# Products of constants on TensorE at four stage ends and at the first wait for pages

**Profiler page.** The page is one execution under the profiler, slowest core; times in us unless marked ns, Lnnn a source line. Parts: engine busy times, 40 slices in busy tenths (PEclk is TensorE's granted clock), DMA queues, the critical chain, the costliest instruction groups (busy, mean ns, idle before and its releaser), DMA issues. The chain is left out here.

```text
span 717.9 us, 12310 instructions; the slowest of 8 cores (705.1 to 717.9 us)
## 1 busy us (share of the span) xinstructions
PE 644.0 (90%) x5006; PEld 518.8 (72%) x5006; DVE 330.0 (46%) x671; ACT 213.3 (30%) x426; POOL 161.0 (22%) x200
## 2 busy tenths in 40 slices
PE   2999998979499999999999999999986999998794
PEld 2899997557378788788887778878773576766572
DVE  3655545940434254535454245454235222331895
ACT  4234462410412312333223331323121222331441
POOL 0055100103313214423333341442110000000441
PEclk9999998867577888999999999999997999999898
DMA  7776725707633244324634435441029910000731
GB/s 217 208 269 206 271 90 158 260 32 114 206 112 108 95 146 141 122 87 136 219 106 148 126 121 162 153 156 33 21 75 280 311 49 1 0 1 0 226 127 59
DMA packets 41852, 96.04 MB, mean 134 GB/s; under 512 B 7362, under 2 KB 23490, under 8 KB 39236
## 3 DMA queue, kind: packets, MB, share of 16 engines
q1 hardware_dynamic: 38212, 74.28, 33.4%
q0 software_dynamic: 3584, 20.97, 8.5%
HBM read 85.26 MB, written 9.98 MB: 133 GB/s over the span
## 5 line engine op out<-in xcount | busy, mean ns | idle before, releaser
L170 PE MATMUL kv_ps<-kv_weights_high,first_xh 128*128 128x512 f32 (+1 forms) x192 | 74.9, 390 | 1.9 <-PEq L100 1.9
L170 PE MATMUL kv_ps<-kv_weights_high,kv_xh 128*128 128x512 f32 (+1 forms) x192 | 75.6, 394 | 0.0
L172 PE MATMUL kv_ps<-kv_weights_high,kv_xl 128*128 128x512 f32 (+1 forms) x192 | 73.4, 382 | 0.0
L171 PE MATMUL kv_ps<-kv_weights_low,kv_xh 128*128 128x512 f32 (+1 forms) x192 | 73.1, 381 | 0.0
L172 PE MATMUL kv_ps<-kv_weights_high,first_xl 128*128 128x512 f32 (+1 forms) x192 | 72.9, 380 | 0.0
L171 PE MATMUL kv_ps<-kv_weights_low,first_xh 128*128 128x512 f32 (+1 forms) x192 | 72.9, 380 | 0.0
L170 PE MATMUL op_ps<-op_xh,op_wh 128*128 128x258 f32 x184 | 57.2, 311 | 15.2 <-DVE op_xl L365 13.8
L172 PE MATMUL op_ps<-op_xh,op_wl 128*128 128x258 f32 x184 | 53.7, 292 | 0.0
L171 PE MATMUL op_ps<-op_xl,op_wh 128*128 128x258 f32 x184 | 53.6, 291 | 0.0
L352 DVE TENSOR_TENSOR op_wl<-op_raw,op_wh 128x1024 fp32r<-128x1024 f32 x23 | 29.0, 1261 | 47.3 <-ACT op_wh L288 47.2
L170 PEld LDWEIGHTS op_ps<-op_xh,op_wh 128*128 128x128 f32 x184 | 36.6, 199 | 15.8 <-issue 13.8
(11 more groups left out here) (329 smaller groups left out, 1312.3 us busy)
## 6 DMA issues: line engine op xcount, KB each, us to landing
op_raw<-w_tiles SPq DMA_DIRECT2D x23, 512.0 KB, 5.0
first_rows<-x_rows SPq DMA_DIRECT2D x16, 512.0 KB
qm_raw<-w_kv SPq DMA_DIRECT2D x16, 336.0 KB, 4.5
mg_w_rest<-w_out SPq DMA_DIRECT2D x9, 512.0 KB, 10.3
mid_w_mem<-w_mem SPq DMA_DIRECT2D x8, 512.0 KB, 6.1
first_xr<-x_t SPq DMA_DIRECT2D x8, 512.0 KB, 4.9
kv_xr<-x_t SPq DMA_DIRECT2D x8, 512.0 KB, 5.4
late_high<-s_keys SPq DMA_DIRECT2D x8, 384.0 KB, 8.1
```

The source lines that it names most:

```text
L170: pe.matmul(out, high_w, high_x, start=start, stop=False)
L171: pe.matmul(out, high_w, low_x, start=False, stop=False)
L172: return pe.matmul(out, low_w, high_x, start=False, stop=stop)
```

**Old kernel.**

- median of three runs: 718.45 us (717.96 to 779.23)
- profiled execution, its own time: 719.75 us
- its span on the slowest core: 717.9 us
- spans of the 8 cores: 705.1 to 717.9 us
- TensorE busy: 644.0 us (90%)
- VectorE busy: 330.0 us (46%)
- mean granted clock, by core: 0.913 to 0.924

**Reference program.**

```python
z = rms_norm(h, norm_g) @ w_in
rq, rk, rv, cq, ckv, kpe, mq, gate = _split_cols(z, IN_SIZES)
...
ret_o, ret_state = retention(rq, rk, rv, state0)
mla_lat = mla_prompt(q_lat, q_pe, ckv, kpe)        # for the sample: over 128 pages of 128 cached rows
mem_o = mem_attend(mq, mk, mv)
...
cat = jnp.concatenate([ret, mla, mem_o], axis=-1) * jax.nn.silu(gate)
return h + cat @ w_out
```

**Change tried.** TensorE gets products of the constant tile with itself, written to a bank that holds nothing needed at that point: 11 at the end of the first stage, 8 at the end of the second, 24 before the first scores of cached pages, 14 at the end of the keys stage and 18 at the end of attention. Two of them also get a wait for the bank to be read.

```diff
+def hold_busy(pe, keep, bank, times):
+    for _ in range(times):
+        pe.matmul(bank[:, 0:P], keep.ones[:, :], keep.ones[:, :], start=True, stop=True)
...
                 pe.wait_ge(ql_ok, 2 * HEADS)
+                hold_busy(pe, keep, ps[:, 6, :], 11)
...
                 mm.then_inc(low_ps, 1)
+                hold_busy(pe, keep, ps[:, 0, :], 8)
...
                 def scores(g):
+                    if g == 0:
+                        hold_busy(pe, keep, ps_s, 24)
                     pe.wait_ge(turn_ok, g + 1)
...
                     if s < BLOCKS:
                         product(s, p)
+                pe.wait_ge(k_ok, BLOCKS)
+                hold_busy(pe, keep, ps_k, 14)
...
                 up(1)
+                pe.wait_ge(ch_ok, len(SLOT))
+                hold_busy(pe, keep, ps[:, 0, :], 18)
```

**Effect.** Run time went up by 0.6%.

The kernel takes 723.06 us (median of 15 runs, 720.94 to 725.75) against 718.48 us before (15 runs). The ratio is 1.006, with a 95% interval of 1.0037 to 1.0083: slower by 4.3 us, clear of the noise and small. The ratios in this document leave out executions in a slower state of the chip (one of the kernel before took 779.23 us), so they differ a little from those of the medians.

The account below looks back on a forecast made before the run. The prediction took the all-engine barriers at the stage ends to bound the kernel: about 8 us of later barriers, less 2 us given back for the clock, gave 724.5 us, between 717 and 731.

Parts of the forecast that it names:

- 3.3 us here: End of attention: 18 products keep TensorE busy until about 667.7 us, so the barrier moves by about 3.3 us.
- the eleven products after the first projection: End of the first stage: these products end about 1 us late at the barrier.
- the eight before the keys stage: End of the second stage: eight products at the half clock, 3.5 us, move the barrier by about 2.5 to 3.
- the fourteen behind the keys stage: End of the keys stage: TensorE's clock has probably fallen, and the products end about 1.5 us late.
- about 8 us, all on the path: Four stage ends: the barrier delays total about 8 us, all lost, as every engine waits at these barriers.
- the clock falls again in most places: Behind the products: barrier tail, transposes and splits leave TensorE idle 2 to 5 us, so its clock falls again.
- The products at the first pages: Before the first scores of pages: 24 products fit into the 11.4 us wait and cost nothing.
- 2 us of clock: After the filled gaps: the amount given back for TensorE's clock, with no gain in the last stage; 2 us.

**Why the prediction was right in the sum and wrong in two of its steps.**

**The main cause: barriers that wait for the constants.** The change makes the kernel 4.3 us slower, 1.006 times, because the products at the stage ends end later than everything else that the barrier waits for. At the end of attention VectorE is done at 665.74 us, TensorE multiplies constants until 669.0, and the merge stage starts at 670.08, 4.3 us behind VectorE in place of 1.08. With these 18 products alone taken out the ratio to the kernel before fell from 1.006 to 0.9991, and with 14 of them put behind the barrier, into a wait of TensorE's own, to 0.9979. The forecast had 3.3 us here, and the stretch from the first scores of attention to the merge stage grew by 3.33.

**The other barriers, as terms.** The forecast said that the eleven products after the first projection come about 1 us late: 0.94. It had 2.5 to 3 us for the eight before the keys stage: 2.99. For the fourteen behind the keys stage it had 1.5 us late: 1.97, with the products mostly at the half clock (5.90 us for 14 on core 1, 4.65 to 6.08 on the eight cores). Together these four terms are 9.2 us where the forecast had about 8; its own terms add up to 8.3 to 8.8.

**Wrong: "about 8 us, all on the path".** The barrier before the keys stage comes 3 us later, but behind it lies the wait for tables, rows and gathered pages, and that wait became shorter, 24.6 us in place of 28.1. With that barrier delayed 2.4 us by GpSimd alone, and no products of constants at all, the wait fell to 25.4 us and the kernel took 0.9998 times the time of before (0.9973 to 1.0024; 2.4 us on the path would be 1.0033). From VectorE's last copy, ahead of this barrier, to the first scores of pages it was 29.5 us before, 28.9 after the change and 29.1 with GpSimd's delay. A barrier's delay had been put down as a loss without asking what the next stage waits for first. Here that is GpSimd's wait for four tables, behind which it issues the first gather of pages: 11.4 us from the barrier to that gather before, 9.3 after the change.

**Wrong: "the clock falls again in most places".** It was at the half level at the start of the merge stage on all eight cores, but at the start of the keys stage on three only, where before it was on all. It held at the first barrier (1.00 from 112 to 115 us on all eight cores, before 0.50 to 0.64), at the first pages (0.81 on seven cores, before 0.50 on all) and at the start of attention. At the first barrier no gain followed: stage two took 37.8 us to VectorE's last operation on its weights, before 37.2. At the start of attention one did. The timelines of TensorE there, first of the kernel before (core 5), then after (core 1):

```profile
544.36 0.37 PE L1839 MATMUL at_ps<-keep_ident,keep_low 128*1 128x128 f32 x1 [4.55 <-PEq L100]
544.66 3.57 PE L1842 MATMUL at_ps<-late_low,keep_z_s 128*1 128x256 f32 x8
548.17 1.40 PE L1846 MATMUL at_ps<-at_diagonal,keep_ones 128*128 128x128 f32 x8
549.41 1.88 PE L1735 MATMUL at_ps<-late_high,keep_q_lat 128*128 128x512 f32 x4
```

```profile
547.54 0.27 PE L1851 MATMUL at_ps<-keep_ident,keep_low 128*1 128x128 f32 x1 [1.02 <-PEq L100]
547.74 1.89 PE L1854 MATMUL at_ps<-late_low,keep_z_s 128*1 128x256 f32 x8
549.56 1.16 PE L1858 MATMUL at_ps<-at_diagonal,keep_ones 128*128 128x128 f32 x8
550.55 1.88 PE L1747 MATMUL at_ps<-late_high,keep_q_lat 128*128 128x512 f32 x4
```

After 1.02 us of idleness in place of 4.55 the four products with 256 columns take 1.89 us and not 3.57, the full clock and not the half, and the first scores come 3.05 us into the stage on every core, before 4.40 to 5.71. The same 3.05 us stand in all four profiled kernels with these fourteen products, and means of 4.9 to 5.2 in the three without. That gives back 1.85 us, nearly all of the 1.97 that the fourteen products cost there. Where TensorE first has to wait for other engines' work behind the barrier the forecast was right: in the merge stage it idled 4.38 us behind its constants and its first products ran at 0.50 as before.

The Trainium skill, "TensorE: Matmul & The Clock Gate", section "Loop structure matters more than you think", says that a long wait for a transfer between products lets the clock fall to half. The kernel before agrees: 0.50 from 180 to 186 us, in its wait of 11.4 us for the first pages.

**Not foreseen: the tail of stage two at the half clock.** Behind the first barrier, over which the clock had held, the products of the memory ended earlier: on core 1 at 147.7 us, and the next work came at 152.0. In between the clock fell, and the chain of tiny products that closes the stage ran at the half clock from its start. Core 1 after, stretches before and in that tail; the last row is core 5 of the kernel before, in its tail:

```profile
146.00:150.00 4.00, 1.68 (x4) 0.37 (x2) 4.00 (x6) 2.67 (x4) 0.00 (x0) 0.81 0.22 87
150.00:156.00 6.00, 3.98 (x19) 3.98 (x19) 1.96 (x3) 0.00 (x0) 0.00 (x0) 0.51 0.12 44
```

```profile
150.00:156.00 6.00, 4.25 (x28) 4.09 (x29) 1.68 (x10) 0.00 (x0) 0.54 (x1) 0.64 0.10 37
```

The tail took 11.0 us on average and not 10.0; with the first two sets taken out it was 9.95. That the change costs this microsecond is not shown: in two kernels that keep the first two sets and differ only at the end of attention the tail took 10.0 and 10.5 us.

**The products at the first pages cost nothing that can be measured**, as forecast, and gained nothing: alone they gave a ratio of 0.9989 (0.9954 to 1.0025). In the whole change they end less than 2 us before the pages come on six of the eight cores, and the first scores with the transposes behind them go at the held clock (0.81, before 0.50):

```profile
185.53 6.57 PE L178 MATMUL kv_ps<-keep_ones 128*128 128x128 f32 x48
193.76 1.52 PE L1297 MATMUL kv_ps<-kv_turned,keep_q 128*32 128x64 f32 x80 [1.66 <-DVE kv_turned L1170]
195.22 0.75 PE L1258 MATMUL kv_ps<-keep_ident,kv_k 128*128 128x128 f32 x4
```

Before, the same scores took 2.36 us. On the other two cores the products did not fit into the wait: the turned rows lay ready 2.3 and 0.9 us before TensorE came to the scores.

**The sum.** The forecast was 8 us of loss less 2 us of clock, 724.5 us. Measured were 9.2 us at the barriers and 1.0 in the tail, less 3.6 in the transfers' wait and 1.9 at the start of attention; the rest is within what the cores differ by. Loss and return were both larger than forecast, and the time came out 1.4 us below it. That it came so close is luck in part: the larger share of the return came from a wait that the forecast did not have.

**What to carry to other kernels.**

Filling TensorE's gap at a stage end is only free up to the moment when the last other engine ends: size the filling against that engine and not against TensorE's own gap, or put it behind the barrier, in front of TensorE's first wait there. Its clock gives something back where TensorE is the first to work in the next stage (1.85 us at the start of attention, where the barrier came 1.97 us later) and next to nothing where it waits for other engines first. A delay before a stage that begins with transfers can vanish in their wait, so ask what that stage waits for before counting the delay.

**What the runs showed of the hardware.**

The granted clock of the keys stage, 0.81, lies between the half and the full level, and the products show it. The kernel after on core 1, products of 512 columns at that clock, and the stretch that they lie in:

```profile
196.32 0.43 PE L172 MATMUL kv_ps<-kv_weights_high,kv_xl 128*128 128x512 f32 x1
196.58 0.43 PE L170 MATMUL kv_ps<-kv_weights_high,kv_xh 128*128 128x512 f32 x1
196.85 0.43 PE L171 MATMUL kv_ps<-kv_weights_low,kv_xh 128*128 128x512 f32 x1
```

```profile
196.00:198.00 2.00, 2.00 (x9) 1.64 (x9) 0.80 (x6) 1.98 (x2) 0.70 (x2) 0.81 0.00 0
```

They start 0.26 us apart. In the same execution such products start 0.43 us apart at 0.50, in the merge stage, and 0.23 at 1.00, at the end of the keys stage, so this is a third pace. The Trainium skill, "TensorE: Matmul & The Clock Gate", section "Seeing it yourself", names a clock of 13/16 (81.2%) as a third state beside the half and the full one. The granted 0.81 of this row agrees; what sets it no run here shows.

The wait for the first pages, 28 us, fell by some 3 us when its stage began 2.4 to 3 us later, with TensorE's products or with GpSimd's clearing. That was not expected. Both its parts became shorter, from the barrier to the first gather (11.4 us before, 9.3 after the change, 10.0 with GpSimd's clearing) and from that gather to the first scores (16.7, 15.2 and 15.3 us). The cause stays open.
